# Forgetting attention: query scale in the drain, diagonal mask by TensorE in PSUM, bias and maximum in one VectorE instruction

## The chip, the cores and the metric

One core of one Trainium2 chip runs the whole program. The metric is device time in microseconds, the median of the runs. Engines: TensorE (PE in the rows, its weight loads PEld), VectorE (DVE), ScalarE (ACT), GpSimd (POOL); SyncE issues the weight loads from HBM.

## The reference, cut to what matters

The program is two layers of an encoder for 512 prompt rows and 32 sample rows. Layer 0 has four DeltaNet heads and four forgetting-attention heads; only the latter are touched:

```python
def fox_attention(q, k, v, logf):
    F = jnp.cumsum(logf, axis=1)                       # per head
    def block(i):                                      # 128 queries
        s = (jnp.einsum('bqhd,bkhd->bhqk', qi, k) * D ** -0.5
             + Fq[..., :, None] - F[..., None, :])
        s = jnp.where(kpos[None, :] <= qpos[:, None], s, -jnp.inf)
        p = jax.nn.softmax(s, axis=-1)
        return jnp.einsum('bhqk,bkhd->bqhd', p, v)
```

`Fq` is the same for all keys of a query and so falls out of the softmax; the kernel adds only `-F` of the keys, kept as rows `nF`.

## The kernel before

Every engine runs its own list of instructions in order; lists are tied by semaphores. Weight products (line 831) fill most of the time. Between the projections of layer 0 and the DeltaNet work lies the stage of forgetting attention, called the fox stage here.

The stage has 17 units. For each of four heads there are four, the query blocks 0 to 3 of 128 queries with 128, 256, 384 and 512 keys; one more unit (the third in order) holds the 32 sample queries of all four heads, stacked on 128 partitions, with 512 + 32 keys. All engines walk the same loop over `i`:

- TensorE at step `i`: `turn(i-2)` transposes the probabilities (line 956, one instruction for each 128 keys), `values(i-3)` multiplies them with v (line 983, two instructions for each 128 keys), `scores(i+1)` (line 935, two instructions) writes one of two PSUM banks, and at every second step a DeltaNet head's sum of squares (line 1159, four instructions). `scores(u)` waits for `nm_ready` of unit u-2, which frees its bank. The sum of squares of the next head waits until ScalarE's Ln (line 1819) has read the last one.
- VectorE at step `i`: `scored(i)` and `normed(i-1)`, their instructions laid alternately by two generators, then `low(i-4)` (line 2225), and at every second step a DeltaNet head's scaling (line 2367). `scored` is scale and bias (line 2198, PSUM to `probs`), the diagonal mask on the last 128 keys (line 2204, `probs` in place) and the negated maximum (line 2207, to `nm`, signals `nm_ready`), each behind the one before by a semaphore. `normed` is a reciprocal of the row sum (line 2214) that waits for ScalarE's exponentials of unit i-1, and the multiplication of the probabilities (line 2219, signals `p_ready`).
- ScalarE at step `i`: copies the transposed probabilities of i-2 (line 1659), exponentials of unit i with `nm` as bias (line 1647, waits for `nm_ready`), copy of the output of i-3 (line 1669), and DeltaNet pieces: square (line 1829), Ln and Exp (lines 1819, 1822).

The queries `qb_f` come from the projection's drain on VectorE (line 2351, PSUM times `rstd`). The DeltaNet work behind the stage begins when the last `low`, Ln and scaling are done.

Of the kernel before, what the change touches and what calls it, by code (L numbers as in the profile page):

```python
# [5 lines left out]
def build_program(nc, t):  # L6
# [72 lines left out]
    with ctx:  # L79
# [53 lines left out]
        sinks = place("sinks", [128, HQ])  # L133
        eps_col = place("eps_col", [128, 1])
        one_col = place("one_col", [128, 1])

        nm = place("nm", [128, 3, 2])
        rs = place("rs", [128, 3, 2])
# [250 lines left out]
        def fox_units():  # L389
            out = []  # L390
            for h in range(H):
                hd = slice(h * HD, (h + 1) * HD)
                for j, a, P in TOK[:TT]:
                    o = (slice(None), H + h, slice(a, a + P))
                    out.append(unit(kind="fox", P=P, q=[qb_f[:, h, a:a + P]], keys=[[(kb_f[:, h, 0:a + P], a + P)]],
                                    bias=nF[:, h, :], scale=HD ** -0.5, PT=PT0,
                                    v=[(128, [vb_n[:, c, hd]]) for c in range(j + 1)], D=HD, hi=xh[o], lo=xl[o]))
            heads = [slice(h * HD, (h + 1) * HD) for h in range(H)]
            o = (slice(None), slice(H, 2 * H), slice(NPT, N))
            out.insert(2, unit(kind="fox", P=H * NS, stack=H, q=[qb_f[:, h, NPT:N] for h in range(H)],  # L400
                               keys=[[(kpT[:, h, :], PAST), (kb_f[:, h, NPT:N], NS)] for h in range(H)],
                               bias=nF_s[:, :], scale=HD ** -0.5, PT=PT0,
                               v=[(128, [vp_n[:, c, hd] for hd in heads]) for c in range(PAST // 128)] + [
                                   (NS, [vb_n[0:NS, TT, hd] for hd in heads])], D=HD, hi=xh[o], lo=xl[o]))
            return out
# [44 lines left out]
        def score_bank(u, part):  # L450

            return (u % 2 if part == 0 else 2) if UNITS[u]["kind"] == "fox" else 2 * (u % 2) + part
# [370 lines left out]
        def _(pe):  # L823
# [99 lines left out]
            def attention(name, also=lambda i: None):  # L923
                u0, count = GROUP[name]

                def scores(u):
                    U = UNITS[u]
                    if u >= 2:

                        pe.wait_ge(ex_ready if UNITS[u - 2]["kind"] == "cross" else nm_ready, u - 1)  # L930
                    for g, keys in enumerate(U["keys"]):
                        stacked = U["stack"] > 1
                        rows, at = (slice(NS * g, NS * g + NS), 0) if stacked else (slice(0, U["P"]), g * U["nk"])
                        for kT, n in keys:
                            mm = pe.matmul(LP[rows, score_bank(u, at // 512), at % 512:at % 512 + n], U["q"][g],  # L935
                                           kT, start=True, stop=True, skip_group_check=True)
                            at += n
                    mm.then_inc(sc_ready, 1)

                def turn(u):  # L940
# [635 lines left out]
        def _(act):  # L1576
# [60 lines left out]
            def attention(name, also=lambda i: None):  # L1637
                u0, count = GROUP[name]

                def exps(u):  # L1640
# [3 lines left out]
                    for g in range(U["G"]):  # L1644
                        at = slice(g * nk, (g + 1) * nk)
                        cross = U["kind"] == "cross"
                        inst = act.activation(probs_of(u, at), LP[0:P, 2 * s, at] if cross else probs_of(u, at),  # L1647
                                              ACT.Exp, bias=nm[0:P, u % 3, g:g + 1], scale=1.0,
                                              accum_out=rs[0:P, u % 3, g:g + 1])
                    inst.then_inc(ex_ready, 1)  # L1650

# [476 lines left out]
        def _(dve):  # L2128
# [44 lines left out]
            def attention(name, also=lambda i: None):  # L2173
                u0, count = GROUP[name]

                def scored(u):
# [14 lines left out]
                        yield  # L2191
                        return
                    if kind == "fox":
                        for lo_, hi_, b in [(0, min(nk, 512), score_bank(u, 0))] + (
                                [(512, nk, score_bank(u, 1))] if nk > 512 else []):


                            c = step(dve.scalar_tensor_tensor(
                                out=buf[:, lo_:hi_], in0=LP[0:P, b, 0:hi_ - lo_], scalar=U["scale"],
                                in1=U["bias"][0:P, lo_:hi_], op0=ALU.mult, op1=ALU.add))  # L2200
                        yield
                        after(c)
                        if U["stack"] == 1:
                            c = step(dve.tensor_tensor(buf[:, nk - P:nk], buf[:, nk - P:nk], diag_mask[0:P, 0:P], ALU.add))
                            yield
                            after(c)
                        dve.tensor_reduce(nm[0:P, u % 3, 0:1], buf, AX.X, ALU.max, negate=True).then_inc(nm_ready, 1)
                        return
                def normed(u):

# [27 lines left out]


            step(dve.memset(one_col[:, :], 1.0))  # L2240
            dve.wait_ge(param_turned, 1)
            dve.tensor_copy(cols[:, :], MP[:, 3, 256:256 + NROW]).then_inc(param_ready, 1)
            dve.tensor_copy(x[:, :, NPT:N], MP[:, 3, 0:NS * KT].rearrange("p (k n) -> p k n", k=KT))
# [103 lines left out]
            for f in range(NCONV):  # L2347
                if f == 2 * H:
                    dve.wait_ge(conv_act, NCONV)
                dve.wait_ge(product_done, tb + f + 1)  # L2350
                dve.tensor_tensor(two((kb_f, vb_f, qb_f)[f // H][:, f % H, :]), banks(f), two(rstd[:, :]), ALU.mult
                                  ).then_inc(drained, 1)
                if f == 1:
                    gate_chain()
                if f == 3:
# [358 lines left out]
```

## Time and profile before

| | |
|---|---|
| median of 3 runs | 1603.91 us (1602.74 to 1604.93) |
| span of the profiled execution | 1601.2 us, 2.7 us under that median (no other time of it is given) |
| TensorE busy in the span | 1562.6 us (98%), weight loads 1507.0 us (94%) |
| VectorE, ScalarE, GpSimd busy | 655.6, 567.2, 618.2 us |
| chain that ended last, by engine | PE 46%, issue 31%, POOL 17%, DVE 2%, ACT 2% |
| fox stage, first score to first DeltaNet matmul | 213.10 to 256.78 us |

The span runs from the first to the last instruction. A row's duration of a matmul reaches past the start of the next, since matmuls are pipelined; what an instruction costs in an unbroken stretch is the distance from its start to the next start.

### The profile page before, as it was taken

How to read it: one execution, taken by the hardware profiler on the slowest of the kernel's cores; microseconds unless marked ns; L12 is line 12 of the kernel's file. 1: busy time of each engine (PE TensorE's matmuls, PEld its weight loads, DVE VectorE, ACT ScalarE, POOL GpSimd, SP SyncE). 2: the span in 40 equal slices, each digit the busy share in tenths (PEclk: the TensorE clock that was granted, in tenths of full speed). 3: DMA queues.
4: the chain of work that ended last, by engine and by line, in shares of the span. 5: the costliest groups of instructions: out<-in, count | busy, mean ns of one | idle time of the engine just before them, and what ended most of it. 6: DMA issues, size and time to landing. Idle time of an engine off the chain costs nothing.

```text
span 1601.2 us, 31750 instructions
## 1 busy us (share of the span) xinstructions
PE 1562.6 (98%) x13488; PEld 1507.0 (94%) x13488; DVE 655.6 (41%) x1224; ACT 567.2 (35%) x999; POOL 618.2 (39%) x513
## 2 busy tenths in 40 slices
PE   8999998999999999999999999999999999999998
PEld 8999977888998999999999998699899999999997
DVE  4484156355425432323223535834263223232244
ACT  5123254334336422313223313844354223132222
POOL 3754201114561443444544542045424444443441
PEclk9999999999999999999999999999999999999999
DMA  5222211003340222232223223013412223223221
GB/s 152 93 81 81 81 55 61 3 2 119 103 158 31 80 91 94 79 94 92 80 81 105 80 89 137 2 54 106 132 44 90 79 81 105 80 83 103 79 80 56
DMA packets 123062, 131.85 MB, mean 82 GB/s; under 512 B 6286, under 2 KB 115123, under 8 KB 122931
## 3 DMA queue, kind: packets, MB, share of 16 engines
q1 hardware_dynamic: 118128, 125.24, 24.5%
q10 hardware_dynamic: 4802, 4.66, 0.9%
q8 instruction: 107, 1.75, 0.4%
q14 instruction: 25, 0.20, 0.0%
HBM read 122.44 MB, written 7.45 MB: 81 GB/s over the span
## 4 chain that ended last, share of the span: by engine, by line
PE 46%; issue 31%; POOL 17%; DVE 2%; ACT 2%; DMA 1%; ACTq 0%; POOLq 0%; DVEq 0%
PE LP L831 38%; POOL wl L722 17%; PE LP L1217 3%; PE MP L983 1%; PE LP L935 1%; DMA stage<-in_w_in_ab 1%; PE MP L1057 0%; PE MP L1217 0%; PE MP L1201 0%; PE MP L1193 0%; ACT probs L1647 0%; PE MP L1309 0%; PE MP L1074 0%; PE MP L1304 0%; PE MP L956 0%
## 5 line engine op out<-in xcount | busy, mean ns | idle before, releaser
L722 POOL TENSOR_TENSOR wl<-stage,wh 128x512 fp32r<-128x512 f32 x428 | 578.0, 1382 | 797.9 <-ACT wh L1594 785.5
L831 PE MATMUL LP<-xh,wh 128*128 128x272 f32 x2112 | 441.2, 290 | 3.9 <-DVE xl L2155 2.9
L831 PE MATMUL LP<-xl,wh 128*128 128x272 f32 x2112 | 436.6, 288 | 0.0
L831 PE MATMUL LP<-xh,wl 128*128 128x272 f32 x2112 | 436.3, 288 | 0.0
L1594 ACT CAST wh<-stage 128x2048 fp32r<-128x2048 f32 x107 | 203.9, 1905 | 440.6 <-PE LP L831 415.5
L831 PEld LDWEIGHTS LP<-xh,wh 128*128 128x128 f32 x2112 | 331.9, 189 | 6.2 <-DVE xl L2155 4.0
L831 PEld LDWEIGHTS LP<-xl,wh 128*128 128x128 f32 x2112 | 332.6, 189 | 0.0
L831 PEld LDWEIGHTS LP<-xh,wl 128*128 128x128 f32 x2112 | 330.8, 189 | 0.0
L831 PE MATMUL LP<-hl,wh 128*128 128x272 f32 x1024 | 211.3, 288 | 0.0
L831 PE MATMUL LP<-hh,wh 128*128 128x272 f32 x1024 | 210.8, 288 | 0.0
L831 PE MATMUL LP<-hh,wl 128*128 128x272 f32 x1024 | 210.7, 287 | 0.0
L831 PEld LDWEIGHTS LP<-hh,wl 128*128 128x128 f32 x1024 | 160.9, 188 | 0.0
L831 PEld LDWEIGHTS LP<-hl,wh 128*128 128x128 f32 x1024 | 160.3, 188 | 0.0
L831 PEld LDWEIGHTS LP<-hh,wh 128*128 128x128 f32 x1024 | 160.3, 189 | 0.0
L2528 DVE TENSOR_TENSOR hsq<-rel 128x544 f32<-128x544 f32 x64 | 51.4, 803 | 260.1 <-ACT rel L2011 254.2
L2543 DVE TENSOR_TENSOR dtmp<-LP,rstd 128x544 f32<-128x544 f32 x64 | 46.4, 725 | 245.4 <-PE LP L831 245.4
L2011 ACT ACTIVATE rel<-LP 128x544 f32<-128x544 f32 x64 | 40.0, 624 | 236.8 <-PE LP L831 236.8
L1619 ACT ACTIVATE sq<-x 128x544 f32<-128x544 f32 x56 | 36.7, 655 | 103.1 <-DVE x L2546 56.2
L2532 DVE TENSOR_TENSOR hl<-hsq,hh 128x544 fp32r<-128x544 f32 x64 | 69.7, 1089 | 2.2
L805 POOL TENSOR_TENSOR BT<-LT,level 128x256 f32<-128x256 f32 (+1 forms) x24 | 18.2, 773 | 135.5 <-DVE LT L2428 103.2
L2155 DVE SCALAR_TENSOR_TENSOR xl<-x,cols,xh 128x544 fp32r<-128x544 f32 x48 | 49.5, 1042 | 41.3 <-ACT xh L1624 39.9
L2148 DVE TENSOR_TENSOR acc<-acc,sq 128x544 f32<-128x544 f32 x49 | 49.0, 1000 | 16.1 <-ACT sq L1619 14.7
(415 smaller groups left out, 1668.7 us busy)
## 6 DMA issues: line engine op xcount, KB each, us to landing
stage<-in_w_up SPq DMA_DIRECT2D x32, 1024.0 KB, 5.4
stage<-in_w_down SPq DMA_DIRECT2D x32, 1024.0 KB, 5.2
stage<-in_w_in_ab SPq DMA_DIRECT2D x13, 1024.0 KB, 5.3
stage<-in_w_xkv SPq DMA_DIRECT2D x8, 1024.0 KB, 5.2
stage<-in_w_in_c SPq DMA_DIRECT2D x6, 1024.0 KB, 5.0
stage<-in_w_out_ab SPq DMA_DIRECT2D x4, 1024.0 KB, 9.4
stage<-in_w_xq SPq DMA_DIRECT2D x4, 1024.0 KB, 5.3
stage<-in_w_xo SPq DMA_DIRECT2D x4, 1024.0 KB, 5.6
```

Of the source, the lines that this page charges most:

```text
L722: pool.tensor_tensor(wl[s][:, part], stage[s][:, part], wh[s][:, part].bitcast(f32), ALU.subtract).then_inc(w_lo, 1)
L805: pool.tensor_tensor(BT[s][0:P, k % 2, :, 0:C], LT[s][0:P, :, 0:C], lower, ALU.mult).then_inc(inv_pool[s], 1)
L831: mm = pe.matmul(LP[:, 2 * slot + half, 0:b - a], weights, X[part][k][:, a:b], start=(first and n_ == 0), stop=(last and n_ == 2), skip_gr ...
L1217: return pe.matmul(out, lhsT, rhs, start=start, stop=stop, skip_group_check=True)
L1594: act.copy(wh[s][:, :], stage[s][:, :]).then_inc(w_hi, 1)
L1619: act.activation(sq[:, k % 2, :], x[:, k, :], ACT.Square).then_inc(sq_ready, 1)
L2011: act.activation(rel[:, k % 2, :].rearrange("p (a n) -> p a n", a=2), LP[:, 2 * (k % 2):2 * (k % 2) + 2, 0:HALF], ACT.Relu).then_inc(relu_ ...
L2148: dve.tensor_tensor(acc[:, :], acc[:, :], sq[:, k % 2, :], ALU.add).then_inc(sq_used, 1)
L2155: dve.scalar_tensor_tensor(out=xl[:, k, :], in0=x[:, k, :], scalar=gain(n_, k), in1=xh[:, k, :].bitcast(f32), op0=ALU.mult, op1=ALU.subtra ...
L2528: dve.tensor_tensor(hsq[:, k % 2, :], rel[:, k % 2, :], rel[:, k % 2, :], ALU.mult).then_inc(hsq_ready, 1)
L2532: dve.tensor_tensor(hl[:, k, :], hsq[:, k % 2, :], hh[:, k, :].bitcast(f32), ALU.subtract).then_inc(h_ready, 1)
L2543: dve.tensor_tensor(two(dtmp[:, k % 2, :]), banks(k), two(rstd[:, :]), ALU.mult).then_inc(drained, 1)
```

## The change

The factor 1/sqrt(128) moves from the scores to the drain of the queries. TensorE adds the diagonal mask to the last 128 columns of the scores, as an identity matmul onto the same PSUM columns. VectorE then does bias, sign and minimum in one instruction with a reduced output: it writes minus the score to `probs` and the minimum (which is minus the maximum) to `nm`. The exponential takes scale -1 for these units. The sample unit has two such instructions in a chain, and its mask lies in its bias as before.

```diff
@@ -133,6 +133,7 @@
         sinks = place("sinks", [128, HQ])
         eps_col = place("eps_col", [128, 1])
         one_col = place("one_col", [128, 1])
+        big_col = place("big_col", [128, 1])
 
         nm = place("nm", [128, 3, 2])
         rs = place("rs", [128, 3, 2])
@@ -393,13 +394,13 @@
                 for j, a, P in TOK[:TT]:
                     o = (slice(None), H + h, slice(a, a + P))
                     out.append(unit(kind="fox", P=P, q=[qb_f[:, h, a:a + P]], keys=[[(kb_f[:, h, 0:a + P], a + P)]],
-                                    bias=nF[:, h, :], scale=HD ** -0.5, PT=PT0,
+                                    bias=nF[:, h, :], PT=PT0,
                                     v=[(128, [vb_n[:, c, hd]]) for c in range(j + 1)], D=HD, hi=xh[o], lo=xl[o]))
             heads = [slice(h * HD, (h + 1) * HD) for h in range(H)]
             o = (slice(None), slice(H, 2 * H), slice(NPT, N))
             out.insert(2, unit(kind="fox", P=H * NS, stack=H, q=[qb_f[:, h, NPT:N] for h in range(H)],
                                keys=[[(kpT[:, h, :], PAST), (kb_f[:, h, NPT:N], NS)] for h in range(H)],
-                               bias=nF_s[:, :], scale=HD ** -0.5, PT=PT0,
+                               bias=nF_s[:, :], PT=PT0,
                                v=[(128, [vp_n[:, c, hd] for hd in heads]) for c in range(PAST // 128)] + [
                                    (NS, [vb_n[0:NS, TT, hd] for hd in heads])], D=HD, hi=xh[o], lo=xl[o]))
             return out
@@ -931,10 +932,14 @@
                     for g, keys in enumerate(U["keys"]):
                         stacked = U["stack"] > 1
                         rows, at = (slice(NS * g, NS * g + NS), 0) if stacked else (slice(0, U["P"]), g * U["nk"])
+                        masked = U["kind"] == "fox" and not stacked
                         for kT, n in keys:
                             mm = pe.matmul(LP[rows, score_bank(u, at // 512), at % 512:at % 512 + n], U["q"][g],
-                                           kT, start=True, stop=True, skip_group_check=True)
+                                           kT, start=True, stop=not masked, skip_group_check=True)
                             at += n
+                        if masked:
+                            mm = pe.matmul(LP[rows, score_bank(u, 0), at - U["P"]:at], ident[:, :], diag_mask[:, :],
+                                           start=False, stop=True, skip_group_check=True)
                     mm.then_inc(sc_ready, 1)
 
                 def turn(u):
@@ -1645,7 +1650,7 @@
                         at = slice(g * nk, (g + 1) * nk)
                         cross = U["kind"] == "cross"
                         inst = act.activation(probs_of(u, at), LP[0:P, 2 * s, at] if cross else probs_of(u, at),
-                                              ACT.Exp, bias=nm[0:P, u % 3, g:g + 1], scale=1.0,
+                                              ACT.Exp, bias=nm[0:P, u % 3, g:g + 1], scale=1.0 if cross else -1.0,
                                               accum_out=rs[0:P, u % 3, g:g + 1])
                     inst.then_inc(ex_ready, 1)
 
@@ -2191,20 +2196,19 @@
                         yield
                         return
                     if kind == "fox":
-                        for lo_, hi_, b in [(0, min(nk, 512), score_bank(u, 0))] + (
-                                [(512, nk, score_bank(u, 1))] if nk > 512 else []):
-
-
-                            c = step(dve.scalar_tensor_tensor(
-                                out=buf[:, lo_:hi_], in0=LP[0:P, b, 0:hi_ - lo_], scalar=U["scale"],
-                                in1=U["bias"][0:P, lo_:hi_], op0=ALU.mult, op1=ALU.add))
-                        yield
-                        after(c)
-                        if U["stack"] == 1:
-                            c = step(dve.tensor_tensor(buf[:, nk - P:nk], buf[:, nk - P:nk], diag_mask[0:P, 0:P], ALU.add))
+                        first = min(nk, 512)
+                        inst = dve.tensor_tensor_reduce(buf[:, 0:first], LP[0:P, score_bank(u, 0), 0:first],
+                                                        U["bias"][0:P, 0:first], -1.0, big_col[0:P, :], ALU.add,
+                                                        ALU.min, nm[0:P, u % 3, 0:1])
+                        if nk > 512:
+                            c = step(inst)
                             yield
                             after(c)
-                        dve.tensor_reduce(nm[0:P, u % 3, 0:1], buf, AX.X, ALU.max, negate=True).then_inc(nm_ready, 1)
+                            inst = dve.tensor_tensor_reduce(buf[:, 512:nk], LP[0:P, score_bank(u, 1), 0:nk - 512],
+                                                            U["bias"][0:P, 512:nk], -1.0, nm[0:P, u % 3, 0:1], ALU.add,
+                                                            ALU.min, nm[0:P, u % 3, 0:1])
+                        inst.then_inc(nm_ready, 1)
+                        yield
                         return
                 def normed(u):
 
@@ -2238,6 +2242,7 @@
 
 
             step(dve.memset(one_col[:, :], 1.0))
+            step(dve.memset(big_col[:, :], 3e38))
             dve.wait_ge(param_turned, 1)
             dve.tensor_copy(cols[:, :], MP[:, 3, 256:256 + NROW]).then_inc(param_ready, 1)
             dve.tensor_copy(x[:, :, NPT:N], MP[:, 3, 0:NS * KT].rearrange("p (k n) -> p k n", k=KT))
@@ -2348,8 +2353,12 @@
                 if f == 2 * H:
                     dve.wait_ge(conv_act, NCONV)
                 dve.wait_ge(product_done, tb + f + 1)
-                dve.tensor_tensor(two((kb_f, vb_f, qb_f)[f // H][:, f % H, :]), banks(f), two(rstd[:, :]), ALU.mult
-                                  ).then_inc(drained, 1)
+                if f < 2 * H:
+                    dve.tensor_tensor(two((kb_f, vb_f)[f // H][:, f % H, :]), banks(f), two(rstd[:, :]), ALU.mult
+                                      ).then_inc(drained, 1)
+                else:
+                    dve.scalar_tensor_tensor(out=two(qb_f[:, f % H, :]), in0=banks(f), scalar=HD ** -0.5,
+                                             in1=two(rstd[:, :]), op0=ALU.mult, op1=ALU.mult).then_inc(drained, 1)
                 if f == 1:
                     gate_chain()
                 if f == 3:
```

On VectorE, units 3 and 4 in order (384 and 512 keys of head 0): before, the steps of `scored` alternate with those of `normed`; `probs` are the scores or probabilities, `nm` the negated maximum, `rr` the reciprocal.

```order
L2198 SCALAR_TENSOR_TENSOR probs_61<-LP,nF 128x384
L2214 RECIPROCAL rr<-rs 128x1
L2204 TENSOR_TENSOR probs_61<-probs_61,diag_mask 128x128
L2219 TENSOR_SCALAR probs_61<-probs_61,rr 128x544
L2207 TENSOR_REDUCE nm<-probs_61 128x1
L2198 SCALAR_TENSOR_TENSOR probs_61<-LP,nF 128x512
L2214 RECIPROCAL rr<-rs 128x1
L2204 TENSOR_TENSOR probs_61<-probs_61,diag_mask 128x128
L2219 TENSOR_SCALAR probs_61<-probs_61,rr 128x384
L2207 TENSOR_REDUCE nm<-probs_61 128x1
```

The same place of the changed kernel, where the `ISA` rows are the new instruction and the reading of its reduced value:

```order
L2200 ISA probs_61,nm<-LP,nF,big_col 128x384
L2200 ISA nm 128x1
L2218 RECIPROCAL rr<-rs 128x1
L2223 TENSOR_SCALAR probs_61<-probs_61,rr 128x544
L2200 ISA probs_61,nm<-LP,nF,big_col 128x512
L2200 ISA nm 128x1
L2218 RECIPROCAL rr<-rs 128x1
L2223 TENSOR_SCALAR probs_61<-probs_61,rr 128x384
```

The maximum of a unit now stands ahead of the reciprocal that waits for the unit before; it stood behind it, and behind the multiplication.

On TensorE, one cycle of four units in the middle of the stage, before (`LP<-kb_f,qb_f` are scores, `MP<-ident,probs` transposes, `MP<-PT,vb_n` values, `head_squares,ones` the DeltaNet sums):

```order
L935 MATMUL LP<-kb_f,qb_f 128x384
L1159 MATMUL LP<-head_squares,ones 128x272 x2
L956 MATMUL MP<-ident,probs_61 128x128
L983 MATMUL MP<-PT_98,vb_n 128x128 x4
L935 MATMUL LP<-kb_f,qb_f 128x512
L956 MATMUL MP<-ident,probs_61 128x128 x2
```

The same place of the changed kernel:

```order
L937 MATMUL LP<-kb_f,qb_f 128x384
L941 MATMUL LP<-diag_mask,ident 128x128
L1164 MATMUL LP<-head_squares,ones 128x272 x2
L961 MATMUL MP<-ident,probs_61 128x128
L988 MATMUL MP<-PT_99,vb_n 128x128 x4
L937 MATMUL LP<-kb_f,qb_f 128x512
L941 MATMUL LP<-diag_mask,ident 128x128
L961 MATMUL MP<-ident,probs_61 128x128 x2
```

One mask matmul stands behind the scores of each of the 16 prompt units; nothing else changes places.

## Rows read from the trace of the kernel before

**Rows 1.** Windows: length, busy of PE, PEld, DVE, ACT, POOL; granted clock; DMA.
```profile
213.10:256.78 43.68, 38.77 (x304) 29.27 (x303) 34.77 (x112) 35.68 (x99) 0.00 (x0) 1.00 0.15 48
256.78:366.00 109.22, 101.65 (x1723) 89.66 (x1724) 53.14 (x124) 38.04 (x117) 22.70 (x28) 0.94 0.08 24
```
**Rows 2.** Timeline of TensorE, one cycle: start, duration, line, operation, count, idle before.
```profile
236.12 0.66 PE L956 MATMUL MP<-ident,probs 128*128 128x128 f32 x4
...
237.35 0.81 PE L935 MATMUL LP<-kb_f,qb_f 128*128 128x384 f32 x2
238.00 1.08 PE L1159 MATMUL LP<-head_squares,ones 128*128 128x272 f32 x4
238.91 0.27 PE L956 MATMUL MP<-ident,probs 128*128 128x128 f32 x1
239.02 1.06 PE L983 MATMUL MP<-PT,vb_n 128*128 128x128 f32 x8
239.92 1.02 PE L935 MATMUL LP<-kb_f,qb_f 128*128 128x512 f32 x2
240.78 0.38 PE L956 MATMUL MP<-ident,probs 128*128 128x128 f32 x2
...
241.22 0.39 PE L935 MATMUL LP<-kb_f,qb_f 128*128 128x128 f32 x2
242.18 1.15 PE L1159 MATMUL LP<-head_squares,ones 128*128 128x272 f32 x4 [0.57 <-ACT rstd L1819]
...
244.73 0.66 PE L956 MATMUL MP<-ident,probs 128*128 128x128 f32 x4 [0.19 <-DVE probs L2219]
```
**Rows 3.** Timeline of ScalarE, the same cycle.
```profile
236.30 0.40 ACT L1647 ACTIVATE probs<-probs,nm 128x128 f32<-128x128 f32 x1
...
240.56 0.62 ACT L1647 ACTIVATE probs<-probs,nm 128x384 f32<-128x384 f32 x1 [0.47 <-DVE nm L2207]
...
244.90 0.40 ACT L1647 ACTIVATE probs<-probs,nm 128x128 f32<-128x128 f32 x1
```
**Rows 4.** Timeline of VectorE, the unit of 384 keys in that cycle.
```profile
238.92 0.55 DVE L2198 SCALAR_TENSOR_TENSOR probs<-LP,nF 128x384 f32<-128x384 f32 x1
...
239.51 0.29 DVE L2204 TENSOR_TENSOR probs<-probs,diag_mask 128x128 f32<-128x128 f32 x1
...
239.98 0.54 DVE L2207 TENSOR_REDUCE nm<-probs 128x1 f32<-128x384 f32 x1
```
**Rows 5.** VectorE's groups by form, whole span: count, busy us, mean ns.
```profile
L2612 DVE CUSTOM_DVE_ANT_0 sA<-LP,bias_q,neg_sinks 128x256 f32<-128x256 f32 x48 | 20.3, 480 | 0.5 <-PE LP L1466 0.5
L2612 DVE CUSTOM_DVE_ANT_0 sA<-LP,bias_q,neg_sinks 128x128 f32<-128x128 f32 x16 | 4.6, 347 | 0.0
L2612 DVE DVE_READ_ACCUMULATOR2_ANT nm_q<- 128x1 f32 x64 | 5.3, 83 | 0.0
L2507 DVE SCALAR_TENSOR_TENSOR q_x<-LP,rstd 128x544 f32<-128x544 f32 x8 | 5.8, 725 | 40.0 <-PE LP L831 24.4 <-ACT rstd L1635 15.6
L2351 DVE TENSOR_TENSOR qb_f<-LP,rstd 128x544 f32<-128x544 f32 x4 | 2.9, 724 | 26.5 <-PE LP L831 26.5
```
**Rows 6.** Timelines of VectorE and TensorE, start of the stage.
```profile
218.34 0.79 DVE L2198 SCALAR_TENSOR_TENSOR probs<-LP,nF_s 128x512 f32<-128x512 f32 x2 [1.62 <-PE LP L935]
219.94 1.19 PE L1159 MATMUL LP<-head_squares,ones 128*128 128x272 f32 x4 [0.86 <-DVE nm L2207]
```
**Rows 7.** Timeline of TensorE: the other cycles' first transposes, and the stage's end.
```profile
227.33 0.60 PE L956 MATMUL MP<-ident,probs 128*128 128x128 f32 x4
...
253.15 0.66 PE L956 MATMUL MP<-ident,probs 128*128 128x128 f32 x4 [0.44 <-DVE probs L2219]
...
256.78 0.37 PE L1175 MATMUL MP<-gates,chunk_upper 128*128 128x16 f32 x2 [0.72 <-issue]
```
**Rows 8.** Windows behind the stage, columns as in the first group.
```profile
258.27:262.83 4.56, 4.56 (x57) 3.68 (x56) 0.24 (x2) 0.38 (x4) 0.00 (x0) 0.63 1.06 347
262.83:265.80 2.97, 2.97 (x58) 2.42 (x57) 2.23 (x5) 0.38 (x1) 0.97 (x1) 1.00 0.77 252
```

## The prediction

> **What bounds the kernel now.** I read the windows first: the fox stage is 43.68 us of the span, the stretch behind it to 366 us, where the DeltaNet work ends, 109.22 us [rows 1]. In the fox stage three engines are nearly full: TensorE 38.77, ScalarE 35.68, VectorE 34.77 us. So no gain can exceed the few microseconds in which the fullest one stands still, and taking work off one engine helps only until the next is full. Then I read the timelines of one cycle, four units of one head, on each engine; the cycle shows which wait ends last.
>
> The cycle from the transposes at 236.12 to those at 244.73 takes 8.61 us [rows 2]. TensorE's work in it, by distances from start to start: ten transposes at 0.11 (238.91 to 239.02); twenty value instructions at 0.1125 (eight from 239.02 to 239.92), 2.25; scores of 384 keys 0.65 (237.35 to 238.00), of 512 keys 0.86 (239.92 to 240.78), of 128 and 256 keys 0.22 and 0.43, an estimate by the same 0.11 for each 128 columns of an instruction; two sums of 0.91 (238.00 to 238.91), 1.82. Together 7.33 us, so TensorE loses 1.28 us in each cycle. Two rows say where: the sum at 242.18 waits for ScalarE's Ln, and the transposes at 244.73 wait for VectorE's probabilities [rows 2].
>
> Both go back to VectorE. The unit of 384 keys has its scores drained at 238.92, masked at 239.51, and its maximum is out at 240.52, 1.60 us after the drain began; the instructions between belong to the unit before [rows 4]. ScalarE waits 0.47 us for that maximum at 240.56 and has no other wait shown between 236.30 and 244.90, so its own work in a cycle is at most 8.60 - 0.47 = 8.13 us [rows 3]. Ln follows the exponential, and TensorE's sum follows Ln. In short, a late maximum holds ScalarE, and ScalarE's delay reaches TensorE.
>
> **The change, part by part.**
>
> *VectorE.* For 384 keys it loses 0.55 + 0.29 + 0.54 = 1.38 us of scale, mask and maximum [rows 4]. The new instruction runs elsewhere in this kernel, on 128 and 256 columns: 347 and 480 ns, plus 83 ns for reading the result [rows 5]. That is 133 ns for each further 128 columns; extended, 613 and 746 ns for 384 and 512 columns, an estimate, plus 83. So 1.38 becomes 0.70 us, and since the maximum no longer stands behind the reciprocal and the multiplication of the unit before, it comes about 0.9 us sooner after the scores (1.60 to 0.70). That is more than the 0.47 us that ScalarE waits. VectorE's load falls by about half in `scored` and it stops being late. Bounds of the unseen sizes: at the slope 746, and 0.2 us more for each, which the 0.4 us left over would still cover in most units.
>
> *Drain of the queries.* Four drains change from a form of 724 ns to one of 725 ns [rows 5]; they stand behind projection products, for which VectorE waited 26.5 us. Nothing. If that cover were gone it would be 4 ns. One constant is set in a tile at the start, where VectorE waits for TensorE's first transposes; nothing either, or some 83 ns, the shortest row here [rows 5], if that cover were gone. The exponential's scale of -1 instead of 1 is a field of the same instruction.
>
> *TensorE.* Sixteen mask matmuls are added, each with 128 columns in two instructions like the scores of 128 keys: 0.22 us each, 3.5 us in all, 0.88 in each cycle. The trace has no such accumulation onto columns just written by scores, so I bound it: 0.11, the price of a one-instruction transpose, and 0.39, if TensorE had to wait for the preceding result as long as a pair of 128 columns lasts from its start to its last end (the row at 241.22) [rows 2]. I take 0.22, since in this stretch every pair of instructions costs its columns.
>
> [...]
>
> *What is late next.* TensorE then has 7.33 + 0.88 = 8.21 us of work in a cycle against ScalarE's 8.13: TensorE is the bound, and ScalarE is close behind. So the change frees about 1.28 us of waiting in a cycle and spends 0.88 of it.
>
> **The sum.** Cycles are counted between the transposes of the 512-key units, at 227.33, 236.12, 244.73 and 253.15 [rows 2, 7]:
>
> - 227.33 to 236.12, 8.79 us, becomes 8.21: 0.58.
> - 236.12 to 244.73, 8.61, becomes 8.21: 0.40.
> - 244.73 to 253.15, 8.42: no scores of a next head, so TensorE has only 8.21 - 0.65 of scores - 0.44 of two masks = 7.12, and ScalarE with about 8.1 sets it: 0.3.
> - 213.10 to 227.33: TensorE waits 0.86 us at 219.94 for the sample unit's maximum, whose drain begins at 218.34 when its scores are done [rows 6]. That chain gets some 0.3 us shorter (two instructions with their readings, 746 + 83 and about 250 + 83 ns, an estimate by the same slope, and a reciprocal between them, against 1.6 us up to 219.94), but two masks ahead of the scores make it start 0.44 us later. The later masks meet small waits. I put 0.1.
> - 253.15 to 256.78, the drain of the last unit: the same instructions, nothing.
>
> Sum 1.4 us. Behind the stage nothing changes, and that work starts on the stage's end, so it moves forward whole. From the profiled span, 1601.2 - 1.4 = 1599.8; the median stands 2.7 above the span, so 1602.5 us.
>
> **The rivals.**
>
> 1. *The mask matmul waits for the scores (slower).* At 0.39 us a mask costs 0.17 more; some fourteen of them stand where TensorE is full, 2.4 us more, 1.0 us slower than before: 1604.9. It turns from gain to loss at about 0.22 + 1.4/14 = 0.32 us a mask. For it: the two write the same columns back to back. Against it: the weight products also add onto one bank in unbroken rows, and the scores' own two instructions write the same columns at 0.11 each. Chance 0.12.
> 2. *The masks are hidden or cheap (faster).* At 0.11 TensorE has 7.77 us in a cycle and ScalarE's 8.13 sets it: 0.66 + 0.48 + 0.3, and some 0.6 at the start, 2.0 us: 1601.9. Chance 0.13.
> 3. *The clock behind the stage.* [...] Chance 0.13. [...]
> 4. *The change does not do what it says.* VectorE is quicker, but ScalarE is what TensorE really waits for, with its 8.13 us plus hand-overs: then the cycles stay near 8.5 and the stage's length stays: 1603.7. For it: ScalarE is the row's releaser at 242.18. Against it: ScalarE itself waits 0.47 us ahead of that. Chance 0.12.
>
> **How the numbers follow.** The forecast has 0.50. Its own range is 1601.5 to 1603.5: masks of 0.18 to 0.26 us move it by 14 x 0.04 = 0.6, the start and the last cycle by 0.3. A difference of 0.2%, 3.2 us, is about what a measurement of this kernel can tell from none; every case but the third with luck lies inside it. Faster by more: half of rival 3 and the far end of rival 2, 0.10. Slower by more would need masks of over 0.5 us: 0.03. Same: 0.87. The range reaches from rival 3 to rival 1 with the 1 us by which the runs of before differ from their median: 1600.0 to 1605.3.
>
> **What would show it.** Right: the mask rows 0.22 us from start to next start; the new instruction near 0.61 and 0.75 us on 384 and 512 columns; no ScalarE wait for `nm` in the middle cycles; TensorE without a wait at the second sum of a cycle; cycles near 8.2 us; the stage about 1.4 us shorter. Wrong: mask rows at 0.3 us or more; cycles at 8.5 with TensorE still waiting for Ln; a granted clock that differs in the DeltaNet stretch by more than the stage moved.

## The result, and the profile after

The changed kernel takes 1600.25 us, median of 22 runs (1596.87 to 1603.67); the kernel before, on the same chip, 1603.83 us (22 runs, 1599.81 to 1612.13). The ratio is 0.9976, 95% interval [0.9967, 0.9984]: 3.9 us faster [2.6, 5.3]. I had forecast 1602.5 us, 1.4 us faster, and called 3.2 us the bound of what can be told from no change. The time lies inside my range, at its lower end, but the gain is over twice the forecast and clear of zero.

The windows of the fox stage and of the stretch behind it, in the profile after (span 1601.6 us, its own time 1603.34 us, one of the longer runs), answer to [rows 1]; columns: start and end, length, busy time and instructions of PE, PEld, DVE, ACT, POOL, granted clock, DMA share, GB/s.

```profile
214.82:257.31 42.49, 40.75 (x336) 33.17 (x335) 26.57 (x97) 36.26 (x99) 0.00 (x0) 1.00 0.16 51
257.31:367.00 109.69, 102.43 (x1718) 89.93 (x1718) 52.33 (x123) 37.23 (x117) 21.69 (x27) 0.92 0.08 24
```

The stage is 42.49 us instead of 43.68, 1.2 us shorter. VectorE fell from 34.77 to 26.57 us; TensorE rose from 38.77 to 40.75.

One cycle on TensorE after, as in [rows 2]; the mask's rows are those of L941:

```profile
237.44 0.66 PE L961 MATMUL MP<-ident,probs 128*128 128x128 f32 x4
...
238.60 0.81 PE L937 MATMUL LP<-kb_f,qb_f 128*128 128x384 f32 x2
239.25 0.38 PE L941 MATMUL LP<-diag_mask,ident 128*128 128x128 f32 x2
239.47 1.08 PE L1164 MATMUL LP<-head_squares,ones 128*128 128x272 f32 x4
...
243.14 0.39 PE L941 MATMUL LP<-diag_mask,ident 128*128 128x128 f32 x2
243.36 1.08 PE L1164 MATMUL LP<-head_squares,ones 128*128 128x272 f32 x4
...
245.72 0.55 PE L961 MATMUL MP<-ident,probs 128*128 128x128 f32 x3
```

From one first row to the next the cycle takes 8.28 us (8.61 before). A mask costs 0.22 us from start to start (239.25 to 239.47). No row of the cycle has a wait: the second sum, which stood 0.57 us for ScalarE's `rstd` [rows 2], follows its mask at once at 243.36. ScalarE's exponential of 384 keys, which waited 0.47 us for `nm` [rows 3], starts without a wait:

```profile
240.86 0.62 ACT L1652 ACTIVATE probs<-probs,nm 128x384 f32<-128x384 f32 x1
```

The new instruction on VectorE, by form (count, busy us, mean ns), where three stood before [rows 4]:

```profile
L2200 DVE CUSTOM_DVE_ANT_0 probs<-LP,nF,big_col 128x512 f32<-128x512 f32 x4 | 3.0, 750 | 5.7 <-PE LP L941 5.7
L2200 DVE CUSTOM_DVE_ANT_0 probs<-LP,nF,big_col 128x384 f32<-128x384 f32 x4 | 2.5, 614 | 0.0
L2200 DVE DVE_READ_ACCUMULATOR2_ANT nm<- 128x1 f32 x17 | 1.4, 82 | 0.0
```

My extended prices were 613 and 746 ns. VectorE now waits for TensorE's masks, 5.7 us ahead of the four instructions of 512 columns.

So the stage gives 1.2 us. Where do the other 2.7 us come from? Four things outside the stage differ between the profiles of before and of after, none with an instruction that the change touches:

- **The end.** From the last MLP matmul's start (`LP<-hh,wl`) to the span's end 15.30 us before (1585.95 to 1601.24), 13.73 us after. The outputs' transfers, median us from issue to landing (last number), before and then after:

```profile
o_y_prompt<-y_rows SPq DMA_DIRECT2D x4, 512.0 KB, 4.2
o_y_sample<-y_rows SPq DMA_DIRECT2D x1, 128.0 KB, 4.4
```

```profile
o_y_prompt<-y_rows SPq DMA_DIRECT2D x4, 512.0 KB, 3.3
o_y_sample<-y_rows SPq DMA_DIRECT2D x1, 128.0 KB, 3.1
```

- **Time around the span** (a run's time minus its span). 1.68 to 1.79 us in the 22 runs of after; over the 151 runs of before whose span is known (r1's among them) 2.06 to 3.39, mean 2.34.
- **Waits for weights in the memory products.** Of 0.7 us or more, before has two in the second layer, after one in the first. TensorE's timeline, before and then after:

```profile
1118.32 0.38 PE L831 MATMUL LP<-mh,wh 128*128 128x256 f32 x1 [0.73 <-DVE kvT L2501]
1120.84 0.39 PE L831 MATMUL LP<-mh,wh 128*128 128x256 f32 x1 [0.74 <-POOL wl L722]
```

```profile
452.47 0.39 PE L832 MATMUL LP<-mh,wh 128*128 128x256 f32 x1 [0.74 <-POOL wl L723]
```

  From their first to their last matmul the two memory products take 25.21 and 26.65 us before, 26.44 and 25.13 after. So the waits mostly change places: together 0.3 us less than in this profile of before, and no less than in r1's (25.26 and 26.08).

- **The MLPs.** From the first to the last matmul of the first MLP's second product (`LP<-hh` and `LP<-hl`) 335.63 us before, 335.38 after; from the second layer's cross attention to the last MLP matmul 431.71 and 431.45.

The granted clock varies between executions of one kernel: its mean over the span was 0.992 to 0.998 in the 22 runs of after. Behind the stage this profile of after has two falls in a row; the window answers to [rows 8] and is worse than before:

```profile
258.30:266.20 7.90, 7.90 (x89) 6.25 (x91) 1.11 (x5) 0.77 (x5) 0.00 (x0) 0.58 0.93 295
```

### The profile page after: what moved, and what is told of

It is laid out like the page before. It is cut to its first block, busy times and chain, and to the rows that moved or that the text cites. A ratio compares the mean times of both kernels' runs of the same rounds, so it can differ in the third digit from the quotient of the medians.

```text
span 1601.6 us, 31800 instructions
## 1 busy us (share of the span) xinstructions
PE 1566.0 (98%) x13520; PEld 1511.3 (94%) x13520; DVE 647.4 (40%) x1210; ACT 568.2 (35%) x999; POOL 618.9 (39%) x513
## 3 DMA queue, kind: packets, MB, share of 16 engines
q8 instruction: 107, 1.75, 0.5%
## 4 chain that ended last, share of the span: by engine, by line
PE 48%; issue 31%; POOL 17%; DVE 2%; ACT 1%; DMA 1%; POOLq 0%; ACTq 0%; DVEq 0%
PE LP L832 38%; POOL wl L723 17%; PE LP L1222 3%; PE MP L988 1%; PE LP L937 1%; DMA stage<-in_w_in_ab 1%; PE MP L961 0%; PE LP L1164 0%; PE MP L1062 0%; PE MP L1222 0%; PE MP L1206 0%; PE MP L1198 0%; PE MP L1079 0%; PE MP L1314 0%; PE MP L1309 0%
```

## The experiments

Every kernel was timed beside the kernel before on the same chip. "Stage" is the distance from the fox stage's first score to the first gate matmul of DeltaNet, in the profile. Differences in us follow from the ratios unless said otherwise. Of each edit only the lines that matter are shown; `-` and `+` are against the kernel that it starts from.

**e1: the added tile alone.**

```
+        big_col = place("big_col", [128, 1])
+            step(dve.memset(big_col[:, :], 3e38))
```

> The kernel before with only the new constant tile and its setting, so that every tile behind it lies 32 bytes further on, as in the changed kernel. The stage is 1.2 us shorter in the changed kernel's profile (42.49 against 43.68), the timed gain is 3.9 us. Layout theory: the missing 2.7 us come from the moved addresses, so this kernel is 2 to 3 us faster than before. Clock theory (the granted clock falls less often or elsewhere behind a stage that ends differently) and chance theory: no change, within 1 us.

1603.47 us, ratio 1.0006 [0.9990, 1.0022]; stage 43.70. The tile alone doesn't carry the gain. But both MLP stretches are the short ones, 335.38 and 431.44, and the end is 13.73 us, with three weight waits in the second layer's memory product, not two.

**e2: the masks alone**, VectorE's scale with bias and its maximum left as they were.

```
+                            mm = pe.matmul(LP[rows, score_bank(u, 0), at - U["P"]:at], ident[:, :], diag_mask[:, :],
+                                           start=False, stop=True, skip_group_check=True)
-                            c = step(dve.tensor_tensor(buf[:, nk - P:nk], buf[:, nk - P:nk], diag_mask[0:P, 0:P], ALU.add))
```

> The kernel before with one part of the change alone: the diagonal mask is added by TensorE in PSUM, scale and bias, and the maximum stay two instructions on VectorE. Each prompt unit loses 0.29 us on VectorE and gains 0.22 us on TensorE. If the gain comes from taking the maximum out from behind the reciprocal and the multiplication, this part gives little: stage 43.0 to 43.7 us, time within 1 us of before. If TensorE's added work alone were harmless and VectorE's load the bound, the stage would be some 1 us shorter and the time 1 to 2 us less.

1603.49, ratio 0.9999 [0.9983, 1.0014]; stage 44.38, 0.7 us above the upper end of what was expected. The end is 13.73 us and the time around the span 1.69 to 1.77, as in after, with the long MLPs. Moving the mask gains nothing in the stage by itself; the shorter VectorE instruction has to come with it.

**e3: the change without mask matmuls.** The causal mask inside the diagonal blocks is left out.

```
-                            mm = pe.matmul(LP[rows, score_bank(u, 0), at - U["P"]:at], ident[:, :], diag_mask[:, :],
-                                           start=False, stop=True, skip_group_check=True)
```

> The changed kernel without the sixteen mask matmuls (it leaves out the causal mask inside the diagonal blocks). If TensorE is the bound of the changed stage, the cycles fall from 8.28 us to ScalarE's 7.9 to 8.1, the stage to about 41.2 us, and the time by 1.2 to 1.6 us more than the changed kernel. If the masks lie beside other work, the stage stays at 42.5 us and the time at the changed kernel's.

1599.00, ratio 0.9971 [0.9956, 0.9987]; stage 40.39, 2.1 us under after's. The sixteen masks cost 3.5 us of TensorE and 2.1 us of the stage: TensorE is the bound with them; its rows show 0.99 us of waits for other engines in the stage with the masks and 1.22 us without.

**e4: after, with idle-filling matmuls in TensorE's last two waits of the stage.**

```
+                        if name == "fox" and i == count + lag:
+                            keep_busy(1, LP[:, 1, :])
                         values(u0 + i - lag - 1)
+                        if name == "fox" and i == count + lag:
+                            keep_busy(4, LP[:, 1, :])
```

> The changed kernel with five idle-filling identity matmuls in TensorE's two last waits of the stage (one ahead of the last values, four behind them). Clock theory: with less standing still at the stage's end, the granted clock falls less often in the first 10 us behind it, where a fall costs 1.6 to 1.7 us: the time is 0.5 to 1.7 us less than the changed kernel's, and the run's mean clock is higher. If falls there do not hang on these waits: same time within 0.5 us and the clock at 0.63 or lower again in the same stretch of the profile.

1598.01, ratio 0.9968 [0.9952, 0.9983]; stage 42.49. TensorE's idle time ahead of the gate matmuls, 0.73 us in after as 0.72 in [rows 7], is filled, and the window behind the stage stays at full clock:

```profile
256.00:262.00 6.00, 6.00 (x110) 5.02 (x109) 1.60 (x7) 0.77 (x5) 0.14 (x1) 1.00 0.97 288
```

Falls come later, between 310 and 334 us (mean clock 0.79 there); after's profile has its own between 318 and 342 (0.86). That the filling keeps the clock up is not shown. r4, the changed kernel again without filling, has the wait of 0.73 us and no fall there either:

```profile
257.61 0.36 PE L1180 MATMUL MP<-gates,chunk_upper 128*128 128x16 f32 x2 [0.73 <-issue]
256.00:262.00 6.00, 5.27 (x78) 4.57 (x77) 1.25 (x6) 0.65 (x5) 0.00 (x0) 1.00 0.52 166
```

Of the sixteen profiles of this study without filling, three have no fall in the first 10 us behind the stage (r3, r4, e8); of the two with it, e4 and e12, neither has one. Nor does e4's gain over after need the clock: its two memory products take 50.04 us together, against 51.57 in after, since the first layer's weight wait is gone.

**r1 and r2: the kernel before and the changed kernel again, unedited**, to learn what repeats.

> The kernel before again, for a second profile of it. The stage is 43.7 us again. Open is where the timed gain beyond the 1.2 us of the stage lies: 0.6 us of it is time around the span (2.3 us mean for before, 1.73 for the changed kernel). Chance theory: stretches that differed by 1 to 1.6 us between the two profiles with no fall of the clock in them (from the last layer-1 window row to the second cross-attention, 113.33 against 111.81; from the last MLP product to the end, 15.30 against 13.73) take other values in this profile. Fixed-to-the-kernel theory: they are 113.3 and 15.3 again.

> The changed kernel again, on the same chip as the kernel before. The stage is 42.5 us again, the time around the span 1.73 us again. Chance theory: the two stretches vary as in the kernel before. Fixed-to-the-kernel theory: 111.8 and 13.7 again. Ratio to before 0.9976 as on record, or nearer to 0.9990 if the first comparison was lucky.

r1 1602.89, ratio 0.9991 [0.9977, 1.0005]; r2 1599.07, 0.9974 [0.9960, 0.9989]. What differed outside the stage repeats: r1 has its end at 15.37 us, one weight wait in the second layer, the long MLPs, 2.07 to 3.33 us around the span; r2 13.74 us, the wait in the first layer, the short MLPs, 1.69 to 1.76 us. So these belong to the kernels and are not chance, except that r1's memory products are as short together as after's.

**e5: no mask matmul; VectorE adds the mask into the bias**, blocks of a head from last to first.

```
-                for j, a, P in TOK[:TT]:
+                for j, a, P in TOK[TT - 1::-1]:
+                        masked = step(dve.tensor_tensor(own, own, diag_mask[0:P, 0:P], ALU.add))
```

> The changed kernel with no mask matmul: VectorE adds the diagonal mask to the bias row in place, one 128-column addition ahead of each prompt unit, which works because the blocks of a head are taken from the last to the first. If TensorE's masks set the changed stage and VectorE has time to spare, cycles fall to ScalarE's 7.9 to 8.0 us and the stage to 40.3 to 41.5 us, 1.0 to 2.2 us less than the changed kernel. If VectorE's addition (0.29 us) delays the maximum, or the long block at the start of a head costs more than it gives, the stage stays at 42 us or more.

1603.61, ratio 0.9992 [0.9977, 1.0007]; stage 42.17. The stage is 1.5 us shorter than before. The gain is 1.3 us and not clear of zero (3.7 faster to 1.1 slower), with the wait in the second layer's memory product and 1.75 to 3.12 us around the span. The stage's 1.5 us fits this; the 3.9 us of after lies just outside it.

**e6: after, with the reciprocal and the multiplication of the unit before ahead of the new instruction.**

```
+                    if name == "fox":
+                        for g in reversed(turns):
+                            for _ in g:
+                                pass
+                        turns = []
```

> The changed kernel with VectorE's old place of the maximum: in each step the reciprocal and the multiplication of the unit before come first, then the one fused instruction. If the gain comes from the maximum standing ahead of them, it is lost: ScalarE waits for it again, cycles at 8.5 us or more, the stage at 43.5 to 45 us (the masks' 0.88 us in a cycle stay). If shorter work on VectorE alone is what helps, the stage stays at 42.5 to 42.8 us.

1600.04, ratio 0.9976 [0.9960, 0.9992]; stage 42.49, as after. ScalarE now waits 0.29 us for the maximum at 239.83, and nothing gets longer: the order was not what mattered, since TensorE is the bound.

**e7: the kernel before, with sixteen more TensorE instructions at its start**, in a wait of 2.40 us ahead of 17.0 us.

```
                     keep_busy(3 if i else 7, LP[:, 3, :])
+                if i == 0:
+                    for _ in range(16):
+                        pe.matmul(LP[:, 3, 0:32], ident[:, :], ident[:, 0:32], start=True, stop=True,
+                                  skip_group_check=True)
```

> The kernel before, with 16 more small identity matmuls (32 columns) on TensorE in its wait of 2.40 us at 14.6 to 17.0 us; nothing else. The fox stage should stay at 43.7 us. Theory that the part of the gain outside the stage comes with the number of TensorE instructions in the program (it is the same as after's here), not with the stage: the time around the span is 1.73 us as in every run with the mask matmuls, instead of 2.1 or more; the weight waits of about 1 us leave the second layer's memory product and appear in the first one's; in all 0.6 to 2 us faster than before, about 1602. Rival, that the gain comes from the masks as work in the stage or from chance: around the span 2.06 us or more, the waits in the second layer, 1603 to 1604.

1601.61, ratio 0.9994 [0.9982, 1.0007]; stage 43.71. In total it can't be told from before (2.9 us faster to 1.1 slower), but the marks moved: the waits sit in the first layer's memory product, the end is 13.73 us, and the time around the span is 2.08 to 2.18 in all 11 runs, without the tail to 3.4. The level of 1.73 expected there and the short MLPs did not come (335.63): these go with something else.

**e8: after, with the same sixteen.**

> The changed kernel with the same 16 small matmuls at the start. Stage 42.5 us on either theory. If the time around the span and the place of the weight waits follow the number of TensorE instructions, they can change here as well (around the span other than 1.73 us; total up to 2 us longer than after, 1600 to 1602). If they follow the mask matmuls' presence in the stage, 1.73 us and the same total as after, about 1600.

1600.78, ratio 0.9982 [0.9970, 0.9994]; stage 42.49, 1.67 to 1.76 us around the span. Neither memory product has a weight wait of 0.7 us or more in its profile, and together they take 50.15 us: the place of the waits moved again. The total doesn't show that shortening.

**e9: GpSimd adds the mask into the bias**, order from last to first as in e5.

```
+                    pool.tensor_tensor(own, own, diag_mask[0:U["P"], 0:U["P"]], ALU.add).then_inc(bias_masked, 1)
```

> The changed kernel without mask matmuls; GpSimd, idle in this stage, adds the mask in place into the bias's own 128 columns, blocks of a head from last to first. The output is complete. If VectorE's addition was what held the like version with the mask in the bias (stage 42.17 us), the stage falls to about 40.5 us, near the version without any mask (40.39): total about 1599 us with a time around the span of 2.1 us or more. If the order from last to first held it, the stage stays at about 42 us: 1601 to 1603.

1601.41, ratio 0.9989 [0.9977, 1.0001]; stage 41.98. My reason was wrong: taking the addition off VectorE gains 0.2 us. Once in each cycle TensorE still waits for probabilities:

```profile
240.45 0.55 PE L969 MATMUL MP<-ident,probs 128*128 128x128 f32 x3 [0.73 <-DVE probs L2233]
```

e5 waits 0.72 us at the same place, so the order from last to first, which both share, is the likely cause; e11 keeps the order of after, and its stage is shorter (40.56 us).

**e10: the form of the changed program without its work**: before, with e1's tile and e7's sixteen instructions.

> The kernel before with the added tile and its memset, and with the 16 small identity matmuls in TensorE's wait at 14.6 to 17.0 us: the form of the changed program, none of its work. The fox stage should stay at 43.7 us. Theory that the gain outside the stage comes with the program's form: the time around the span is 1.73 us in every run, the two MLPs are 0.25 us shorter each, the end is 13.73 us from the last MLP instruction and not 15.3, no weight waits in the second layer's memory product; in all after's time plus the stage's 1.2 us, about 1601.3, so 2 to 2.6 us faster than before. Rival, that it comes with the stage or by chance: within 0.8 us of before, 1603 to 1604.

1601.90, ratio 0.9979 [0.9966, 0.9993]: 3.4 us faster, with a stage of 43.71. Around the span 1.68 to 1.80 us; MLPs 335.38 and 431.45; end 13.73. The weight wait stands where after has it:

```profile
449.70 0.39 PE L832 MATMUL LP<-mh,wh 128*128 128x256 f32 x1 [0.75 <-POOL wl L723]
```

**r3 and r4: the form-only kernel and the changed kernel beside each other on one chip.**

> The form-only kernel again. If form gives what the stage does not, it stands 2 to 3 us under before here too, with 1.73 us around the span. Rival: within 0.8 us of before.

> The changed kernel again, beside the form-only kernel. If the rest of its gain is form, it stands 1.2 us under that kernel, the length that its stage is shorter (0.7 to 2 us by chance of the runs), and 3.2 to 4.2 us under before. Rival, that the stage's work carries the whole gain: 3 us or more under the form-only kernel.

r3 1601.43, ratio 0.9987 [0.9974, 1.0001]; r4 1600.47, 0.9970 [0.9957, 0.9983]. By the means of that chip, before 1604.28 (20 runs), form 1601.88 (12), after 1600.29 (9): 2.4 us for the form and 1.6 for the rest, against 1.2 us in the stage. The form's own interval reaches just to no change here; e10's doesn't.

**e11: GpSimd writes each unit's masked bias row ahead of it**, in the order of after, with e7's sixteen; **e12: the same with e4's filling.**

```
+                        pool.tensor_copy(m[:, own[j]:own[j] + a], row[:, 0:a]).then_inc(bias_masked, 1)
+                    to = row[:, a:a + P] if j == TT - 1 else m[:, own[j] + a:own[j] + a + P]
+                    pool.tensor_tensor(to, row[:, a:a + P], diag_mask[:, :], ALU.add).then_inc(bias_masked, 1)
```

> The changed kernel without mask matmuls, with the 16 small matmuls at the start. GpSimd, idle in this stage, writes each unit's masked bias row ahead (copies of 128 and 256 columns and an addition on 128, into space that holds weights before and after the stage), so the blocks keep their order from first to last and VectorE adds nothing. The output is complete. The stage should be that of the version without any mask, 40.4 us against after's 42.5. If form and stage add up, 2.1 us under after: about 1597.9. Rival, that GpSimd's rows come late or its work slows VectorE: stage 41.5 us or more, 1599 to 1600.

> The same, with five idle-filling identity matmuls in TensorE's last two waits of the stage. Stage 40.4 us; if filling takes away a fall of the granted clock behind the stage as it did before, a further 1 to 2 us: about 1596.5, the fastest version. Rival: the falls only come later, and it equals the version without filling, about 1598.

e11 1599.48, ratio 0.9962 [0.9949, 0.9975]; e12 1596.75, ratio 0.9948 [0.9928, 0.9967], the fastest of all, 8.3 us under before. As in e4, e12's first layer has no weight wait: its memory products take 50.03 us, e11's 51.62, which is 1.6 of the 2.0 us between the means of the two. The stage in e12, with GpSimd's 4.83 us in what was an idle engine:

```profile
213.05:253.61 40.56, 39.00 (x315) 29.91 (x313) 26.79 (x97) 35.22 (x99) 4.83 (x12) 1.00 0.16 54
```

Half of GpSimd's 24 instructions run ahead of the stage, from 199 us on in e11, and the other twelve beside it; e11's stage is 40.56 us. e11's total came out 1.6 us above the sum expected, within what the runs scatter.

**Where the form acts.** The profile shows transfers of the program's own instructions, of 0.02 MB each (16 to 20 us apart around the memory products in before and after). In before, one falls into the outputs' transfers; half a microsecond's window, by DMA queue (packets, MB, share):

```profile
q1 hardware_dynamic: 64, 0.20, 99.7%
q8 instruction: 1, 0.02, 16.4%
```

That window is 1594.20 to 1594.70, behind the first output's issue at 1592.15. In after the last such transfer runs alone at 1587.60 to 1588.10, ahead of the first output's issue at 1594.08:

```profile
q8 instruction: 1, 0.02, 12.8%
```

In e10 it runs alone too (at 1585.1, first output 1591.25), as in e7. Of the eighteen profiles of this study, three have that transfer among the outputs (before, r1 and e3, whose TensorE instructions number as before's), and these three are those in which the last output lands late, in 4.4 to 4.8 us; in the other fifteen it is 3.1, in twelve with the last transfer ahead of the outputs (all kernels with more TensorE instructions) and in three with it behind the last landing (e1, e5 and e9). Around the first memory product the transfers move as well: one comes some 13 us behind the product's first matmul in before, 10 in after and e7, 6 in e4, 3.5 in e8; with 0, 16, 21 and 32 more TensorE matmuls in the program it comes earlier each time. The weight waits of 0.7 us or more (0.73 to 0.77 in all 18 profiles) follow the same division: in the second layer's memory product in all six profiles without more TensorE instructions, in none of the twelve with them; of these nine have one in the first layer, and e4, e8 and e12 none. That a transfer of instructions among the outputs' packets is the cause of the later landing is inferred from these 18 profiles; no run moved such a transfer and nothing else.

## Why the prediction was wrong

The stage went as forecast, with small errors:

- *VectorE*: 614 and 750 ns for 613 and 746; the wait for `nm` gone in the middle cycles. That the maximum stands ahead of the reciprocal and the multiplication was worth nothing: e6 puts it behind them, and the stage stays 42.49.
- *A mask costs 0.22 us*: measured 0.22, so rival 1 falls. Masks are neither hidden nor cheap (e3 gives back 2.1 us), so rival 2 falls. The weight products of before that rival 1 names do run unbroken: from 160.12 to 166.14 us their starts lie 0.25 us apart, for two matmuls of 272 columns, each half of the rows onto its own bank. Weight loads are busy for 33.17 of after's 42.49 us, 78%, which looks like room on TensorE; but in before TensorE issued from 236.12 to 241.22 us without a gap [rows 2], and after's rows show no wait from 226 to 252 us, so here the starts decide and the share misleads.
- *What is late next*: TensorE, as said. Its cycles are 8.33, 8.28 and 8.00 us, from transposes at 229.11, 237.44, 245.72 and 253.72; I had 8.21, 8.21 and 8.12. That is 0.46, 0.33 and 0.42 us of gain for my 0.58, 0.40 and 0.3. In the third I had ScalarE as the bound; the row at 253.72 shows TensorE waiting 0.43 us for VectorE's probabilities, as it did before (0.44):

```profile
253.72 0.66 PE L961 MATMUL MP<-ident,probs 128*128 128x128 f32 x4 [0.43 <-DVE probs L2223]
```

- *The start*: forecast a gain of 0.1, measured a loss of 0.06 (14.29 us for 14.23 before). *The drain*: 3.59 for 3.63.
- Sum of the stage: 1.2 us for 1.4. Rival 4 falls by the cycles. Rival 3 was that the fall of the clock behind the stage goes away, worth the 1.59 us between 4.56 us at 0.63 and 2.97 us at 1.00 [rows 8]. It is not what came, and no run shows that the fall follows TensorE's idling: after's profile has two falls behind the stage, r2's and e6's one, r4's and e8's none (mean clock from 258 to 268 us 0.66, 0.83 and 1.00), all with the same stage of 42.5 us and the same 0.73 us of idling at its end. That the time lies inside the range all the same is luck: the range's lower end was put there for rival 3, and no run shows the 1.59 us as an effect of the stage.

**The step that failed** is "Behind the stage nothing changes, and that work starts on the stage's end, so it moves forward whole", and with it "the median stands 2.7 above the span". I treated some 1560 us outside the stage as fixed because no instruction of the change runs there. But the change also alters the program's form: one tile of 32 bytes ahead of the later ones, and sixteen more TensorE matmuls. e10 has the form and none of the work (its sixteen matmuls stand at the program's start, and its VectorE list is before's but for the tile's setting), and gets 3.4 us on one chip and, as r3, 2.4 us by means on another (median 2.7, interval touching zero). Its parts by the profiles and runs: around the span 0.6 us (means 2.34 and 1.76), the MLPs 0.25 each, the end 1.6 us; the exchange of the weight waits adds between nothing and 0.8 us, by which profiles are compared. That is 2.7 us without the waits, and 3.9 with the stage's 1.2, as measured.

This sum is an account from single profiles. The like sum, each with its own stage, waits and time around the span, comes within 1.5 us of the difference of the means for eleven of the sixteen runs; e1, e2, e5, e8 and e9, whose profiles have the undelayed end, gained 1.1 to 2.1 us less than their sums, where an interval is 1.4 to 1.9 us to either side. In before itself the end seems not to be late each time: in 31 of its 151 runs the time around the span is over 2.7 us, and these have spans 1.7 us shorter by the mean than the 108 runs below 2.3 us. So the split between the end and the time around the span is less sure than that the form gains.

The parts divide between two edits. Instructions: e7 has, and e2 with its sixteen masks, the end without delay (late in three of the six profiles without more TensorE instructions, in none of the twelve with them), the steady time around the span, and the waits' place. Tile: in all 18 profiles the MLPs are short with it and long without it; its edit also adds one VectorE instruction, and no run separates the moved addresses from that. The lower level around the span is 1.7 us with the tile, 2.06 without, with three exceptions: e2 is low without it, and e11 and e12 are at 2.0 with it. What sets that level stays open, as does how the tile shortens the MLPs. That the weight waits follow the instructions is shown; by which transfer each comes about was not traced.

## What to carry to other kernels

This small edit to a 1600 us program had two effects: its work where it stands (1.2 us of the stage), and a shift of the program's form that reached the whole program (3.4 us in e10, 2.4 by means in r3). A gain of a few microseconds is credited to the work only when a kernel with the same form and without the work doesn't have it; that kernel costs a run or two. In the stage itself, the mask was best placed on the engine that stood idle, ahead of its use and in the order that the pipeline already had: 40.56 us in e11 against 42.49.

## What the runs showed of the hardware

- The fused VectorE instruction with its minimum read from PSUM: 345, 484, 614 and 750 ns on 128, 256, 384 and 512 columns, and 82 ns for reading the result (after).
- Accumulating 128 columns onto scores just written: 0.22 us from start to start, the price of the scores' own 128 columns (after).
- GpSimd beside the others: 0.46 us for an addition on 128x128, 0.40 us for a copy on 128x256 (e11).
- The last outputs land in 3.1 us, and in 4.4 to 4.8 us where a transfer of instructions falls among them (before, r1 and e3; 3.1 in fifteen other profiles).
- The time around the span spreads by at most 0.13 us in kernels with sixteen or more TensorE matmuls added (0.11 in after, 0.12 in e10), and by up to 1.5 us in those without (1.33 in before, 1.53 in e1).
